# Order of loads, stores and tensor work at the entry, and the last gate tile, of a hybrid trunk layer

**Profile.** The page is one execution under the profiler, slowest core; times in us unless marked ns, Lnnn a source line. Parts: engine busy times, 40 slices in busy tenths (PEclk is TensorE's granted clock), DMA queues, the critical chain, the costliest instruction groups (busy, mean ns, idle before and its releaser), DMA issues.

```text
span 1943.9 us, 36576 instructions
## 1 busy us (share of the span) xinstructions
PE 1920.7 (99%) x14754; PEld 1905.0 (98%) x14754; DVE 1300.4 (67%) x1851; ACT 766.2 (39%) x1100; POOL 82.3 (4%) x63
## 2 busy tenths in 40 slices
PE   8999999999999999999999999999999999999998
PEld 8999999999999999999999999999999999999998
DVE  5876766766868686324436478667676678868744
ACT  5733333333524345211127354333333343424534
POOL 0000000000000000201122000000000000000031
PEclk9999999999999999999999999999999999999999
DMA  8223232233554514111113222322323255515133
GB/s 287 69 93 133 82 104 82 82 121 104 200 182 168 165 31 156 44 44 33 32 32 130 65 87 85 104 82 82 132 92 102 84 192 195 201 39 167 56 92 120
DMA packets 147407, 211.51 MB, mean 109 GB/s; under 512 B 6104, under 2 KB 119472, under 8 KB 143856
## 3 DMA queue, kind: packets, MB, share of 16 engines
q1 hardware_dynamic: 147312, 210.16, 32.0%
HBM read 150.91 MB, written 59.23 MB: 108 GB/s over the span
## 4 chain that ended last, share of the span: by engine, by line
PE 90%; DVE 5%; ACT 2%; issue 1%; DMA 1%; POOL 0%; SPq 0%; POOLq 0%; DVEq 0%; ACTq 0%
PE ps L2807 67%; PE ps L2731 20%; DVE xl L2534 1%; PE ps L3114 0%; DMA p_proj<-pj_out 0%; PE ps L3134 0%; PE ps L3009 0%; PE ps L3140 0%; DVE wr_lo L1799 0%; PE ps L3071 0%; PE ps L2942 0%; PE ps L2756 0%; DMA xin<-in_x_prompt 0%; DVE acc L1778 0%; DMA pnat<-in_p_sample 0%
## 5 line engine op out<-in xcount | busy, mean ns | idle before, releaser
L2807 PE MATMUL ps<-op_hi,wr_hi 128*128 128x264 f32 x3696 | 753.6, 285 | 5.6 <-ACT pj_out L1338 3.5
L2807 PE MATMUL ps<-op_lo,wr_hi 128*128 128x264 f32 x3696 | 754.1, 285 | 0.0
L2807 PE MATMUL ps<-op_hi,wr_lo 128*128 128x264 f32 x3696 | 753.5, 285 | 0.0
L2807 PEld LDWEIGHTS ps<-op_hi,wr_hi 128*128 128x128 f32 x3696 | 575.7, 188 | 7.1 <-ACT pj_out L1338 3.8
L2807 PEld LDWEIGHTS ps<-op_lo,wr_hi 128*128 128x128 f32 x3696 | 573.7, 188 | 0.0
L2807 PEld LDWEIGHTS ps<-op_hi,wr_lo 128*128 128x128 f32 x3696 | 573.3, 189 | 0.0
L1164 ACT ACTIVATE wr_hi<-wr_raw 128x512 fp32r<-128x512 f32 (+1 forms) x272 | 165.0, 618 | 368.4 <-DVE wr_raw L1810 138.1
L2731 PE MATMUL ps<-xh,wh 128*128 128x352 f32 x888 | 196.7, 329 | 0.6 <-DVE x L2487 0.3
L1799 DVE TENSOR_TENSOR wr_lo<-wr_raw,wr_hi 128x512 fp32r<-128x512 f32 (+1 forms) x272 | 176.8, 672 | 26.4 <-ACT wr_hi L1164 20.0
L2731 PE MATMUL ps<-xh,wl 128*128 128x352 f32 x888 | 190.0, 322 | 0.0
L1164 ACT ACTIVATE wr_hi<-wpair 128x512 fp32r<-128x512 f32 (+1 forms) x204 | 124.5, 615 | 151.5 <-PE ps L2807 139.0
(11 more groups left out here) (293 smaller groups left out, 1638.1 us busy)
## 6 DMA issues: line engine op xcount, KB each, us to landing
h_ops<-hq SPq DMA_DIRECT2D x22, 1848.0 KB, 7.0
op_raw<-h_ops SPq DMA_DIRECT2D x28, 1056.0 KB, 8.2
wpair<-in_w_ffn_up SPq DMA_DIRECT2D x22, 1024.0 KB, 5.4
wpair<-in_w_ffn_gate SPq DMA_DIRECT2D x21, 1024.0 KB, 9.0
wpair<-in_w_ffn_down SPq DMA_DIRECT2D x16, 1024.0 KB, 8.8
wst<-in_w_in SPq DMA_DIRECT2D x22, 512.0 KB, 3.8
op_raw<-h_ops SPq DMA_DIRECT2D x14, 792.0 KB, 4.8
wpair<-in_w_ffn_down SPq DMA_DIRECT2D x8, 768.0 KB, 6.2
```

The lines of the kernel that those rows point to most:

```text
L2807: last = pe.matmul(ps[:, out + h, 0:TQ], w_[idx][:, m, :], x_[:, n, h * TQ:h * TQ + TQ], start=idx in (0, 1, 3) and m == 0 and w_ is wr_hi ...
```

**Starting point.**

| | before |
|---|---|
| median of 3 runs | 1948.67 us (1947.14 to 1949.42) |
| the profiled execution's own time | 1945.85 us |
| its span | 1943.9 us |
| mean granted TensorE clock | 0.997 |
| TensorE busy | 1920.7 us (99%) |
| VectorE busy | 1300.4 us (67%) |
| ScalarE busy | 766.2 us (39%) |
| GpSimd busy | 82.3 us (4%) |
| DMA | 211.51 MB, mean 109 GB/s |

**Reference program.**

```python
def trunk_layer(x, p, conv_hist, gla_s0, lw):
    x = x + 0.5 * swiglu(rms_norm(x, n_f1), wg1, wu1, wd1)
    h = rms_norm(x, n_mix) @ w_in
    ...                                   # gMLP, short conv and GLA mixers on the columns of h
    x = x + jnp.concatenate([y_a, y_b, y_c], axis=-1) @ w_o
    x = x + 0.5 * swiglu(rms_norm(x, n_f2), wg2, wu2, wd2)
    gate = jax.nn.sigmoid(rms_norm(x, n_ple) @ w_ple_gate)
    x = x + gate * (p.astype(x.dtype) @ w_ple_proj)
    return x, conv_new, s_new, v_rows
# then y = rms_norm(x, final_norm)
```

**Change tried.** Six things change. (1) SyncE issues the first seven x tiles ahead of the first store of the projection, the other two right behind it, and the half of x after all twelve stores; the second up weights' load waits for four squares of x, since x tiles 2 and 3 now lie in its buffer. (2) p comes in three rounds of three tiles (384 columns) instead of rounds of four, four and one, its later rounds between groups and x tiles; w_ple_proj comes in three parts instead of two halves. (3) ScalarE and VectorE follow the new order, with some weight splits of the first two units moved behind sums or squares. (4) The norm's sums before the gates move from the first gate tile (behind its step 6) to the second one (its step 0). (5) The last gate tile runs its three blocks unbroken; sums and output tiles follow. (6) The seventh gate tile's add to x moves from GpSimd to VectorE.

```diff
+    WP_PARTS = (slice(0, 2 * P), slice(2 * P, 4 * P), slice(4 * P, d))
+    ROUND = 3 * P
...
-        for n, slot in ((2, 3), (4, 4), (6, 6)):
-            xin += [at(f"xin_{n + e}", [P, d], F32, OPS + slot * SLOT + e * d * 4) for e in range(2)]
+        for n, home in ((2, STAGE + 2 * KT * P * 4), (4, OPS + 4 * SLOT), (6, OPS + 6 * SLOT)):
+            xin += [at(f"xin_{n + e}", [P, d], F32, home + e * d * 4) for e in range(2)]
...
-            return {0: r_sample_ffn, 1: r_sample, 2: r_sample_ffn, 3: r_sample}[norm]
+            return {0: r_sample_ffn, 1: r_sample, 2: r_sample_ffn, 3: ps[:, SETS[SET_B], TB:TB + dec]}[norm]
...
-        X_BANKS = (4, 6, 4, 6, 4, 6, 4, 6, 4)
+        X_BANKS = (6, 4, 6, 6, 6, 4, 6, 4, 6)
...                                       SyncE
-            load_row(*ROWS[0], p_in[0])
             load_p(0)
             load_wp(0)
+            load_wp(1)
+            load_row(*ROWS[0], small_in)
+            load_wp(2)
+            for t in range(3):
+                load_x(t)
             load_p(1)
-            load_wp(1)
-            for t in range(4):
+            for t in range(3, 7):
                 load_x(t)
             store_pj(0)
-            load_x(4)
+            load_x(7)
+            load_x(8)
             store_pj(1)
             load_first(1)
             load_first(2)
-            load_x(5)
-            load_x(6)
-            store_pj(2)
-            load_x(7)
-            load_x(8)
-            store_pj(3)
-            load_up(1, ffn_w1[1], slice(0, 2 * P))
-            store_pj(4)
+            for n in range(2, 5):
+                store_pj(n)
             for name, n in ROWS[1:]:
                 load_row(name, n, small_in)
-            for n in range(5, 7):
+            store_pj(5)
+            sp.wait_ge(x_sq, 4)
+            load_up(1, ffn_w1[1], slice(0, 2 * P))
+            for n in range(6, PJ_GROUPS // 2):
                 store_pj(n)
             wait_copied(sp, NTILE + 1)
             sp.dma_start(x_half, x[:, KT // 2:KT, :]).then_inc(spilled, 16)
-            for n in range(7, PJ_GROUPS // 2):
-                store_pj(n)
...                                       GpSimd
-            for j in range(KT - 1):
+            for j in range(KT - 2):
                 pool.wait_ge(ple_set, j + 1)
                 pool.tensor_tensor(x[:, j, :], x[:, j, :], h32[:], ALU.add).then_inc(x_added, 1)
...                                       VectorE
                 dve.tensor_tensor(h32[:], pj[j % 2][:], sg[:], ALU.mult).then_inc(ple_set, 1)
+                if j == KT - 2:
+                    dve.wait_ge(ple_set, j + 1)
+                    dve.tensor_tensor(x[:, j, :], x[:, j, :], h32[:], ALU.add).then_inc(x_added, 1)
...
             last_square_added(1)
+            last_gate_scaled(2)
+            last_tile_added(2)
             y_inverse(0)
             y_inverse(1)
             y_rows(2)
-            last_gate_scaled(2)
-            last_tile_added(2)
             y_rows(3)
             y_rows(4)
+            y_inverse(2)
             y_rows(5)
-            y_inverse(2)
...                                       TensorE
-            pe.wait_ge(p_in[0], 32)
+            p_round(0)
+            keep_busy(8)
+            for g in range(3):
+                proj_group(g)
             rows_as_columns(KT)
-            p_round(0)
-            keep_busy(4)
+            x_tile(0)
+            proj_group(3)
+            x_tile(1)
+            proj_group(4)
+            x_tile(2)
+            proj_group(5)
             p_round(1)
-            keep_busy(4)
+            proj_group(6)
+            x_tile(3)
+            proj_group(7)
             p_round(2)
-            proj_group(0)
-            proj_group(1)
-            for t in range(NTILE + 1):
+            for t in range(4, NTILE + 1):
+                proj_group(4 + t)
                 x_tile(t)
-                proj_group(2 + t)
-            for g in range(NTILE + 3, PJ_GROUPS):
+            for g in range(NTILE + 5, PJ_GROUPS):
                 proj_group(g)
             ffn(0)
...
-                elif j == 1:
-                    pe.wait_ge(log_set, 3)
                 project(u_ple[j], g_gate[j][0], (xg_lo, xg_before(3)) if j == 0 else None,
-                        {6: last_norm} if j == 0 else {}, norm=3)
+                        {0: last_norm} if j == 1 else {}, norm=3)
...
                 for k in range(KT):
-                    if blk == NB - 1 and k == KT // 2:
-                        mean_squares(1)
-                        pe.wait_ge(ple_set, KT + 1)
-                        out_tile(2)
                     last = last_passes(blk, 2 * blk, wh[n % 2][:, k, :], wl[n % 2][:, k, :],
                                        xh_of(3, k), xl_of(3, k), k == 0, k == KT - 1)
                 last.then_inc(last_gate, 1)
-                if blk == 1:
-                    mean_squares(0)
-                    out_tile(0)
-                    out_tile(1)
+            mean_squares(0)
+            out_tile(0)
+            out_tile(1)
+            mean_squares(1)
+            out_tile(2)
```

More of the change, by code:

```diff
@@ L458, in hybrid_trunk @@
         p_in = [sem(f"p_in{n}") for n in range(2)]
+        wp_in = sem("wp_in")
         ple_in = [sem(f"ple_in{n}") for n in range(2)]
@@ L605, in p_ps @@
         def p_ps(g):
-            b = (4, 6, 4)[g]
-            return ps[:, b:b + 2, :]
-        X_BANKS = (4, 6, 4, 6, 4, 6, 4, 6, 4)
+            return ps[:, 4:6, 0:ROUND]
+        X_BANKS = (6, 4, 6, 6, 6, 4, 6, 4, 6)
         def x_ps(t):
@@ L797, in load_p @@
                 if n == 0:
-                    sp.dma_start(pnat[:, 0:4, :], a["p_prompt"][0, 0, 0:4 * P].rearrange("(t p) c -> p t c", p=P)
+                    sp.dma_start(pnat[:, 0:3, :], a["p_prompt"][0, 0, 0:3 * P].rearrange("(t p) c -> p t c", p=P)
                                  ).then_inc(p_in[0], 16)
                     return
-                sp.dma_start(pnat[:, 4:NTILE, :], a["p_prompt"][0, 0, 4 * P:seq].rearrange("(t p) c -> p t c", p=P)
+                sp.dma_start(pnat[:, 3:NTILE, :], a["p_prompt"][0, 0, 3 * P:seq].rearrange("(t p) c -> p t c", p=P)
                              ).then_inc(p_in[1], 16)
@@ L805, in load_wp @@
             def load_wp(n):
-                cs = slice(n * d // 2, (n + 1) * d // 2)
+                cs = WP_PARTS[n]
                 sp.dma_start(wpst[:, :, cs], a["w_ple_proj"][0][:, cs].rearrange("(k p) n -> p k n", p=P)
-                             ).then_inc(ple_in[n], 16)
+                             ).then_inc(wp_in if n == 2 else ple_in[n], 16)
             def store_pj(n):
@@ L1194, in p_hi_round @@
             def p_hi_round(g):
-                w = min(4 * P, T - 4 * P * g)
+                w = min(ROUND, T - ROUND * g)
                 act.wait_ge(p_full, g + 1)
-                act.activation(hp_hi[:, :, 4 * P * g:4 * P * g + w], p_ps(g)[:, :, 0:w], ACT.Copy).then_inc(p_hi, 1)
+                act.activation(hp_hi[:, :, ROUND * g:ROUND * g + w], p_ps(g)[:, :, 0:w], ACT.Copy).then_inc(p_hi, 1)
             def t4_first_hi(m):
@@ L1324, in ffn_rest, with wp_part_hi @@
                     down(f, w)
-            def wp_half_hi(n):
-                cs = slice(n * d // 2, (n + 1) * d // 2)
-                act.wait_ge(ple_in[n], 16)
+            def wp_part_hi(n):
+                cs = WP_PARTS[n]
+                act.wait_ge(wp_in if n == 2 else ple_in[n], 16)
                 act.activation(wph[:, :, cs], wpst[:, :, cs], ACT.Copy).then_inc(wp_hi, 1)
@@ L1364, in _ @@
             p_hi_round(0)
-            wp_half_hi(0)
+            for n in range(3):
+                wp_part_hi(n)
+            for g in range(4):
+                evict(g)
+            x_copy(1)
+            evict(4)
+            x_square(0)
+            evict(5)
             p_hi_round(1)
+            evict(6)
+            x_copy(3)
+            evict(7)
             p_hi_round(2)
[L1368 to L1374, removed]
+            evict(8)
             x_square(1)
[L1376 to L1379, removed]
+            evict(9)
             x_copy(5)
-            evict(7)
+            evict(10)
+            x_square(2)
             act.wait_ge(cols_set, 1)
@@ L1384, in _ @@
             x_part_hi(0, 0, 0)
+            evict(11)
+            x_copy(7)
             x_part_hi(0, 0, 1)
-            evict(8)
+            evict(12)
+            x_square(3)
             x_part_hi(0, 0, 2)
-            x_copy(7)
-            evict(9)
+            evict(13)
             x_part_hi(0, 0, 3)
+            evict(14)
             w_op_hi(0, 0)
-            evict(10)
+            evict(15)
             w_op_hi(0, 1)
-            evict(11)
-            act.wait_ge(wp_lo, 2)
+            evict(16)
+            act.wait_ge(wp_lo, 3)
             for m in range(KP):
                 x_part_hi(0, 1, m)
-                evict(12 + m)
+                if m % 2:
+                    evict(17 + m // 2)
             wait_copied(act, NTILE + 1)
@@ L1401, in _ @@
                 y12(0, m, 4)
```

(82 more changed lines are left out.)

**Outcome.** Run time stayed within half a per cent, up by 0.17%.

| | before | changed |
|---|---|---|
| median | 1948.21 us (18 runs, 1945.57 to 1950.28) | 1951.55 us (18 runs, 1949.89 to 1953.06) |
| ratio, 95% interval | | 1.0017, 1.0010 to 1.0024 |
| the profiled execution's own time, its span | 1945.85 us, 1943.9 us | 1951.42 us, 1949.6 us |

The change makes the kernel slower by 3.3 us (0.17%). The spans differ by 5.7 us, more than the medians: the profiled execution of before is one of its fastest, 2.4 us under its median, while the changed kernel's is at its median. So up to 2.4 us of any difference between these two traces can be luck of the one execution.

What follows compares the result with a forecast made beforehand. TensorE was taken to bound the kernel nearly everywhere, so only its idle or slow time could be won. The terms 5.5 + 1.2 + 1.5 = 8.2 us gave 1940.5 us, range 1936 to 1945.5 us.

Steps and rivals of the forecast that it cites:

- 5.5 us at the entry: Kernel start: of 10.5 us lost to TensorE's idle stretches and low clock, 5.5 us come back through reordered loads and stores.
- 1.2 us at the norm's sums: Before the second gate tile: TensorE's 1.2 us wait for the split norm sum goes, with the sums in that tile.
- 1.5 us at the end: Last gate tile: unbroken, it finishes its third block earlier, and GpSimd's last add moves to VectorE; 1.5 us won.
- the units stay limited by operand preparation: First feed-forward units: ScalarE and VectorE, 9.70 and 8.25 us busy of 10, still limit them.
- The x tile's wait: Entry: waits run through an x tile 6.31 us in transfer; issuing seven x tiles ahead of the first store attacks this.
- the low clock of 0.74: Entry, 20 to 30 us: TensorE busy 5.96 us at clock 0.74, wasting about 0.26 x 6.0 us.
- the long store of the projection: Entry: a store of p's projection takes 8.56 us because the half of x is stored into the same stretch.
- the output tiles would follow the gates: Last gate tile: output tiles that stood inside it run behind it, evictions remain; within the 1.5 us gain estimated there.
- The forecast's way to the other side: Strongest slower case: 3 us lost at each of two places, 1.2 us won at the sums, 1953 us; slower had chance 0.04.
- the up weights behind the four squares: First feed-forward units, in the slower case: the up weights arrive late behind four squares, costing 3 us.
- crowded output tiles: End of the kernel, in the slower case: the output tiles serialise, costing 3 us.

**Why the prediction was wrong.**

It forecast 1940.5 us, 8.2 us less than 1948.67: 5.5 us at the entry, 1.2 us at the norm's sums, 1.5 us at the end. Measured was 1951.55 us against 1948.21, 3.3 us more.

**The main cause: two weight splits moved behind other work on VectorE.** The feed-forward block runs in units of seven products, and a product can't start before VectorE has split off the low part of its weights. The change puts the second unit's first two splits (`w_op_lo(1, 0)`, `w_op_lo(1, 1)`) behind two sums over results, which wait for the first unit's last products, and behind 2.4 us of low parts of x's quarter sums. TensorE finished the first unit at 69.9 us and stood idle for 4.4 us; then it ran at a granted clock of 0.50 and later 0.67, between 70 and 80 us at 0.66 on the mean. With only these two lines moved ahead again on VectorE the kernel took 1944.27 us; with the old order there on ScalarE as well, and the sums behind the low parts, 1944.16 us. So this order costs 7.3 us, give or take 1 us, more than the whole measured loss: these two kernels are 3.3 and 4.4 us faster than the kernel before beside them.

The page "TensorE: Matmul & The Clock Gate" of the Trainium skill, section "Architectural detail: the array is 16× 32×32, not 1× 128×128", says that ScalarE and VectorE take their instructions strictly first in, first out. The trace agrees: the split ran at 73.48 us, behind a sum that waited 1.26 us, though its high part had been ready since 68.2 us.

**The step that failed** is the entry's estimate that 5.5 of 10.5 us come back. It counted what the first unit gets from earlier tiles, and for the rest said only that the units stay limited by operand preparation. It took nothing off for the new order on VectorE: it never asked which instruction of the second unit now comes last on that full engine. The runs showed a wait of 4.4 us and a low clock behind it in that place. The signs were there: in the kernel before, VectorE was 8 to 10 us busy of 10 from 40 to 70 us, TensorE waited at most 0.7 us behind it, the first of the two splits was ready only about 0.3 us before TensorE began the second unit, and the diff reordered exactly this engine there.

**Of the entry's gain**, the part up to the first unit was real. The x tile's wait of 4.0 us and the low clock of 0.74 between 20 and 30 us went, as forecast, and the first unit began 7.5 us earlier. Only 2.9 us were left at its last product, since TensorE ran into waits of 1.4, 2.3 and 1.0 us for operands (the last two by their times, each ending 0.10 us after a split on VectorE, as the profile names no releaser): VectorE was busy 9.86 and 10.0 us of 10 between 40 and 60 us. With the splits in the old order, the stretch up to the second unit's end is 1.8 to 3.3 us shorter than in the trace of the kernel before, in three traces; that trace is 2.4 us faster than its median. The medians give the better figure: with the splits and the end both put back the kernel took 1943.47 us, 5.0 us less than before (3.1 to 7.4 by the interval). Less the 0.4 to 0.9 us of the norm's sums this leaves 4.1 to 4.6 us for the entry, so that the term of 5.5 us would have been about right or somewhat too large without the two splits. The forecast put the long store of the projection down to the half of x and had not seen that the stores would queue behind the x tiles instead: in the changed kernel the half of x is issued last, at 47.0 us, and a store issued at 11.0 us, right behind seven x tiles, still took 9.35 us. ScalarE waited 5.4 us for the stores, against 3.7 us before. With each of these stores cut to 32 of its 352 columns this wait was 0.7 us, and the second unit ended 1.7 to 3.2 us earlier than in three traces with full stores; the median fell by 1.3 us more, which the runs can't tell from nothing. In two of those three traces TensorE waited 2.8 and 2.9 us behind such a store at 40 us and then ran at a granted clock of 0.50 over 4 us. Moving loads ahead of stores kept part of the old wait and moved it to another place.

**The norm's sums**, forecast at 1.2 us: the wait went, another of 0.9 us for weights came, and the stretch from the second unit to the last gate tile is 0.4 to 0.9 us shorter in seven traces than in the one of the kernel before. That is about half the term, if nothing else in that stretch changed; the sums were not put back alone.

**The end**, forecast at 1.5 us of gain, lost. With the end alone put back the kernel took 1949.58 us, 2.0 us less; with it put back on top of the splits, 1943.47 against 1944.16 us, 0.7 us less, which is within the noise. The forecast saw that the output tiles would follow the gates and took this as nearly free. But in the old order TensorE did gate work of the third block while ScalarE computed the roots; unbroken, that work covers the old wait of 2.5 us for the first block's sum of squares, but is used up when TensorE needs the first root, and it waits 2.5 us there. One wait took the place of the other. In three of four traces with this end and this wait the clock then was low (over the 5 us behind the wait 0.50 in two of them and 0.52 in one), in one it stayed at 1.00; the end took 33.7 to 33.9 us in the three and 32.3 us in the fourth, against 31.3 us in the trace of the kernel before, whose clock also stayed at 1.00. Taking the root ahead of the third sigmoid did not help: 1954.89 us, with two more table loads of 1.28 us than in the changed kernel. The old end has as many loads and is faster; there TensorE had gate work of the third block beside them.

**The forecast's way to the other side** named the up weights behind the four squares, and crowded output tiles. The weights were issued at 33.7 us against 31.0 before, and no wait of TensorE or VectorE ended on them; the direction was right at the end and the mechanism at the entry was another.

What stays open: why the clock falls after some idle stretches of 2.2 to 2.5 us and not after others, and how much of the end's loss of at most 2.0 us is this alone. The three rounds of p, the order of the loads and the add on VectorE were not tried one by one.

**What to carry to other kernels.**

When loads come earlier, the next limit is the order of the engines that prepare operands. Follow each of them past the stretch that gets faster, and find for every consumer the first operand it needs: no instruction that waits for the consumer's own results, and no long one for a later use, may stand ahead of it. When work of a bottleneck engine that sat between two dependent steps is moved away, look for what it used to cover; and look at what runs beside the function switches of ScalarE before a root or sigmoid is moved.

**What the runs showed of the hardware.**

The granted clock after an idle stretch was not the same for like stretches. After 2.5 us of waiting near the end it was 0.50 in one trace and 1.00 in another of the same instructions there. Inside the first unit it was 0.53 over the 3 us after a wait of 2.53 us in one trace, and 1.00 after one of 2.38 us at the same place in another. The kernel before stayed at 1.00 after 2.55 us near its end, and was at 0.50 after 3.54 us at 52 us:

```profile
52.20:55.00 2.80, 2.79 (x12) 2.79 (x13) 1.83 (x3) 2.80 (x6) 0.00 (x0) 0.50 0.42 152
```

One edit's effect in a single trace is therefore uncertain by a few us. The kernel with the splits first gave times from 1942.0 to 1942.9 us in 5 of its 11 runs and from 1944.2 to 1945.4 us in the other 6, with none between; that the clock parts these two groups is not shown. Its median of 1944.16 us is the lowest time of the upper group.
